# Modulation products among the projection units, and the norms of one attention inside the other

### What does this kernel compute?

```python
h = rms_norm(x, g_attn); proj = h @ w_in            # dq dk dv sq sk sv, 512 columns each
dq, dk = rms_norm per head                           # 4 heads, 2 x 64 columns
w = softmax(q1 k1 + bias) - lam * softmax(q2 k2 + bias); o_da = rms_norm(w @ dv) * g
# stick-breaking, 8 heads: a = exp(log_sigmoid(z) + sum over s<j<t of log_sigmoid(-z_j)), s < t
o_sb = rms_norm(a @ sv)
x = x + concat(o_da, o_sb) @ w_o
x = x + hier_moe(rms_norm(x))                        # 32 experts, w1, w3, w2: 201 MB of weights
...
mod = silu(c) @ w_ada + b_ada                        # second block; also for c_ctx; 6144 columns
```

### Which lines change?

The 12 modulation products move from the differential attention to behind the projection units 1 to 3, 5 to 7 and 9 to 14, each turned into columns within the next unit; their weights move in the order of loads accordingly. The norms of the stick-breaking output, their splits, and most of the differential output's norm work move into the turns of the differential attention. In the opening the squares alternate between ScalarE and VectorE, each row tile is transposed when it is ready, and the bias product comes behind unit 0. The stick-breaking columns lie in two groups instead of three, the second over two PSUM banks and handled by one instruction.

```diff
+    ADA_AT = {1: 0, 2: 1, 3: 2, 5: 3, 6: 4, 7: 5, 9: 6, 10: 7, 11: 8, 12: 9, 13: 10, 14: 11}
-    grp = [(0, 512), (512, 896), (896, 1280)]
-    blocks = [[0], [1], [2, 3]]
+    grp = [(0, 512), (512, 1280)]
+    SZ = [[P[3 * k], ps[:, 3 * k + 1:3 * k + 3, 0:384]] for k in range(2)]
+    blocks = [[0], [1, 2, 3]]
...
 def tensor(e):
-        (bias product, then the transposes for c, for k, once all rows are normed)
+        for k in range(4):
+            e.wait_ge(xn_act or xn_dve, ...)      # row tile k only
+            for c in range(8):
+                t = e.transpose(P[c][:, 128 * k:128 * k + 128], xn[:, k, 128 * c:128 * c + 128], ident)
+        def ada_product(b):
+            ...
+            for c in range(8):
+                m = mm(e, P[7][32 * (c % 4):32 * (c % 4) + 32, :], CS[:, c, :], w[:, c, :], c < 4, c >= 4)
+        def ada_turn(b):
+            e.wait_ge(ada_row, b + 1)
+            for j in range(4):
+                t = e.transpose(P[7][:, 128 * j:128 * j + 128], AD[b % 2][:, 128 * j:128 * j + 128], ident)
         for n in range(16):
...
+                    if c == 5 and n - 1 in ADA_AT:
+                        ada_turn(ADA_AT[n - 1])
                     m = three(...)
+            if n in ADA_AT:
+                ada_product(ADA_AT[n])
...
         for i in range(18):                       # differential attention
-            if i < 12: (modulation product i)
-            if 1 <= i <= 12: (its transposes)
+                if i in (2, 4, 6, 8):
+                    wo_norm((i - 2) // 2)
+                if i in (10, 14):
+                    turn_rows((i - 10) // 4)
...
-            if i >= 15:
-                wo_norm(i - 15)
-            if i in (14, 15, 17):
-                turn_rows((14, 15, 17).index(i))
+        turn_rows(2)
         out_projection(0)
-        wo_norm(3)
         turn_rows(3)
...
 def scalar(e):                                    # differential attention
+            if i in (3, 5, 7, 9):
+                so_norm((i - 3) // 2)
+            if i in (1, 3, 5, 7):
+                so_square(i // 2)
+            if i in (5, 7, 9, 11):
+                so_high((i - 5) // 2)
+            if i in (11, 15):
+                od_high(i // 4 - 2)
+            if i in (12, 14):
+                wo_high(i // 2 - 6)
-            (all of these from turn 14 on, most behind the last turn)
...
 def vector(e):
+            (in the projection units: ada_rows, the copy of a product, and ada_cols, its reduction)
+            if i in (4, 6, 8, 10):
+                so_gain((i - 4) // 2)
+            if i in (6, 8, 10, 12):
+                so_low((i - 6) // 2)
+            if i in (12, 16):
+                od_low((i - 12) // 4)
+            if i in (13, 15):
+                wo_low((i - 13) // 2)
-            (the copy and the reduction of a product; so_gain, so_low, wo_low behind the last turn)
```

More of the change, by code:

```diff
@@ L158, in body @@
     xn = B1[:, :].rearrange("p (t n) -> p t n", t=4)
-    junk = TMP[:, 0:1024]
+    junk, JX = TMP[:, 0:1024], TMP[:, 1024:2048]
     OHB = TMP[0:32, 3072:3712]
@@ L165, in body @@
     sv = B1[:, 2048:4096].rearrange("p (t n) -> p t n", t=4)
-    ZERO = ring[0:64, 4, 0:1024]
+    ZERO = B1[0:64, 0:1024]
+    ADA_AT = {1: 0, 2: 1, 3: 2, 5: 3, 6: 4, 7: 5, 9: 6, 10: 7, 11: 8, 12: 9, 13: 10, 14: 11}
+    SK_BANKS, DV_BANKS = (4, 5, 6, 3), (4, 5, 6, 3)
     UH, UL = ([again(f"{n}{k}", [128, 1024], "ring", SLOT * 3 + 2048 * k + a) for k in range(2)] for n, a in (("UH", 0), ("UL", 1024)))
@@ L176, in body @@
     ce = small[:, 0:16].rearrange("p (k r) -> p k r", r=2)
-    AD = [B2[:, 2048 + 512 * g:2560 + 512 * g] for g in range(3)]
+    AD = [TMP[:, 2048 + 512 * g:2560 + 512 * g] for g in range(2)]
     E = [[TMP[:, 1024 * k + 512 * j:1024 * k + 512 * j + 512] for j in range(2)] for k in range(3)]
@@ L189, in body, with two @@
     off = [0, 512, 896, 1152]
-    grp = [(0, 512), (512, 896), (896, 1280)]
-    split = [(0, 512), (512, 896), (896, 1152)]
-    blocks = [[0], [1], [2, 3]]
+    grp = [(0, 512), (512, 1280)]
+    SZ = [[P[3 * k], ps[:, 3 * k + 1:3 * k + 3, 0:384]] for k in range(2)]
+    def two(t, g):
+        return t.rearrange("p (b n) -> p b n", b=2) if g else t
+    split = [(0, 512), (512, 1152)]
+    blocks = [[0], [1, 2, 3]]
     odv = TO[:, 2048:4096].rearrange("p (g n) -> p g n", n=128)
@@ L284, in body @@
     SG = [TMP[:, 2048 + 512 * k:2560 + 512 * k] for k in range(2)]
-    items = [I["w_in"][m] for m in PROJ]
-    I_ADA = len(items)
-    items += [I["w_ada_2"][b] for b in range(12)]
+    items, I_PROJ, I_ADA = [], [], {}
+    for n in range(24):
+        if n % 4 == 0:
+            I_PROJ.append(len(items))
+            items.append(I["w_in"][PROJ[n // 4]])
+        if n in ADA_AT:
+            I_ADA[ADA_AT[n]] = len(items)
+            items.append(I["w_ada_2"][ADA_AT[n]])
+    ada_of = {i: b for b, i in I_ADA.items()}
     I_WO = len(items)
@@ L305, in body @@
     where, before, landed = [], [], []
-    line_up, count = [0, 1, 2], [0] * (NSLOT + 3)
+    line_up, count = [], [0] * (NSLOT + 3)
+    early = [0, 1, 2, 4, 1, 0, 2, 4, 0, 2, 1, 4, 2, 1, 0, 4, 1, 2, 1, 2]
     for i in range(len(items)):
-        line_up = {I_EXP + 1: [4], I_EXP + 4: [3], I_EXP + 5: [NSLOT + 2, NSLOT + 1, NSLOT]}.get(i, []) + line_up
-        if i == I_ADA:
-            line_up = [1, 2, 0]
+        if i < I_EXP:
+            line_up = [early[i]]
+        if i == I_EXP:
+            line_up = [0, 4, 1, 2, 3, NSLOT + 2, NSLOT + 1, NSLOT]
         if i == I_IN2:
@@ L342, in body @@
         sem(n) for n in ("prm_in", "cst_in", "ohb_in", "brow_out", "tbr_in", "zero_out"))
+    x_sq, xs_act = sem("x_sq"), sem("xs_act")
     eps_set, zero_set, x_rstd, xn_act, xn_dve, qg_set, brow_mm, brow_cp = (
@@ L369, in body @@
         sem(n) for n in ("go_dve", "go_pe", "go_act", "ov_dve", "ov_pe", "ov_act", "ov_w1", "ov_w3", "ov_w2", "ov_y", "ov_step", "ov_done"))
-    spent = x_in + [prm_in, cst_in, ohb_in, brow_out, tbr_in, zero_out, eps_set, x_rstd, xn_act, xn_dve, qg_set, brow_mm, brow_cp,
+    spent = x_in + [prm_in, cst_in, ohb_in, brow_out, tbr_in, zero_out, eps_set, x_rstd, x_sq, xs_act, xn_act, xn_dve, qg_set, brow_mm, brow_cp,
                     xT_mm, hT_hi, hT_lo, proj_hi, proj_lo, proj_mm, dn_act, dn_mm, dqk_out, dv_out, sq_out, sk_out, sv_out,
@@ L396, in consumed @@
     def consumed(j):
-        if j < I_ADA:
-            return proj_lo, 4 * j + 4
+        if j in ada_of:
+            return ada_mm, ada_of[j] + 1
         if j < I_WO:
-            return ada_mm, j - I_ADA + 1
+            return proj_lo, 4 * I_PROJ.index(j) + 4
         if j < I_EXP:
@@ L444, in sync @@
             e.dma_start(X[:, t, :], I["x"][0, 128 * t:128 * t + 128, :]).then_inc(x_in[t], 16)
-        for i in range(3):
+        e.dma_start(PRM[:, 0:N_PARAM], I["PRM"]).then_inc(prm_in, 16)
+        for i in range(4):
             load(i)
@@ L449, in sync @@
         e.wait_ge(brow_out, 16)
-        for i in range(3, I_ADA + 2):
+        for i in range(4, I_EXP):
             e.wait_ge(*consumed(before[i]))
@@ L457, in sync @@
         e.wait_ge(dn_mm, 8)
[L458 to L461, removed]
+        load(I_EXP)
         load(I_EXP + 1)
@@ L503, in gpsimd @@
     def gpsimd(e):
+        e.wait_ge(xT_mm, 8)
         e.memset(ZERO, 0.0).then_inc(zero_set, 1)
@@ L509, in gpsimd @@
         for i in range(9):
-            for g in (2, 1, 0):
+            for g in (1, 0):
                 if i < 8:
-                    e.wait_ge(sb_relu, 3 * i + 3 - g)
+                    e.wait_ge(sb_relu, 2 * i + 2 - g)
                     for c in blocks[g]:
@@ L515, in gpsimd @@
                 if i >= 1:
-                    e.wait_ge(sb_exp, 3 * (i - 1) + 3 - g)
+                    e.wait_ge(sb_exp, 2 * (i - 1) + 2 - g)
                     for c in blocks[g]:
@@ L558, in tensor @@
     def tensor(e):
[L560 to L565, removed]
-        e.wait_ge(cst_in, 16)
-        for c in range(8):
-            if c == 6:
-                e.wait_ge(brow_cp, 2)
-            for k in range(4):
-                t = e.transpose(P[c][:, 128 * k:128 * k + 128], xn[:, k, 128 * c:128 * c + 128], ident)
-            t.then_inc(xT_mm, 1)
+        e.wait_ge(cst_in, 16)
+        for k in range(4):
+            if k == 2:
+                e.wait_ge(xn_act, 1)
+            else:
+                e.wait_ge(xn_dve, (1, 2, 0, 3)[k])
+            for c in range(8):
+                t = e.transpose(P[c][:, 128 * k:128 * k + 128], xn[:, k, 128 * c:128 * c + 128], ident)
+                if k == 3:
+                    t.then_inc(xT_mm, 1)
+        def ada_product(b):
+            w = slot(I_ADA[b], 8, 512)
+            if b:
+                e.wait_ge(ada_mod, 2 * b - 1)
+            else:
+                e.wait_ge(cs_set, 4)
+                e.wait_ge(brow_cp, 2)
+            e.wait_ge(slot_in[where[I_ADA[b]]], landed[I_ADA[b]])
+            for c in range(8):
```

(208 more changed lines are left out.)

### What does the profiler show before the change?

One profiled execution on the slowest core, in us unless ns is written; L12 is line 12 of the kernel. 1 busy time (PEld: TensorE's weight loads), 2 busy tenths in 40 slices (PEclk: granted clock), 3 DMA queues, 4 the chain that ended last, 5 costly groups with the idle time before them and its releaser, 6 DMA issues.

```text
span 1537.7 us, 16696 instructions
## 1 busy us (share of the span) xinstructions
PE 1434.8 (93%) x6918; PEld 910.6 (59%) x6918; DVE 526.2 (34%) x965; ACT 427.2 (28%) x725; POOL 33.0 (2%) x84
## 2 busy tenths in 40 slices
PE   6999998796999999998999879999999999999996
PEld 5877754484454445444454343555447888887885
DVE  3235557535311211121121045267344222223233
ACT  5237644512100000000200143156334222223222
POOL 0001100000000000000000021000000000000000
PEclk9999999698999999999999999999999999999998
DMA  7421069325699999999999751200004223212201
GB/s 293 135 89 55 1 256 427 165 107 221 273 426 429 427 427 428 427 399 409 394 403 416 286 195 59 79 28 1 0 0 181 93 110 110 89 75 110 83 0 55
DMA packets 30196, 313.87 MB, mean 204 GB/s; under 512 B 3908, under 2 KB 3908, under 8 KB 12456
## 3 DMA queue, kind: packets, MB, share of 16 engines
q1 hardware_dynamic: 22312, 295.06, 46.9%
q10 hardware_dynamic: 6656, 13.53, 2.8%
q0 software_dynamic: 1152, 4.19, 0.8%
HBM read 298.35 MB, written 14.43 MB: 203 GB/s over the span
## 4 chain that ended last, share of the span: by engine, by line
PE 79%; DMA 14%; DVE 3%; ACT 2%; issue 1%; POOL 0%; SPq 0%; ACTq 0%; DVEq 0%; POOLq 0%
PE ps L55 76%; DMA ring<-in_w 7%; DMA B<-in_w 3%; DMA ring<-in_w_ada 2%; PE ps L1061 2%; DMA X<-in_x 1%; PE ps L805 0%; DMA B<-yslots,SMI 0%; POOL B L524 0%; PE ps L571 0%; DVE TMP L1855 0%; DVE WL L1650 0%; DVE X L1653 0%; ACT WH L1559 0%; PE ps L768 0%
## 5 line engine op out<-in xcount | busy, mean ns | idle before, releaser
L55 PE MATMUL ps<-ring,B 128*64 128x512 f32 (+2 forms) x880 | 263.6, 600 | 16.4 <-DMA ring<-in_w 14.7
L55 PEld LDWEIGHTS ps<-ring,B 128*64 128x64 f32 (+1 forms) x880 | 88.2, 147 | 137.9 <-issue 133.6
L55 PE MATMUL ps<-B 128*64 128x512 f32 (+5 forms) x440 | 146.6, 562 | 7.7 <-DMA ring<-in_w 5.9
L55 PE MATMUL ps<-B,B 128*128 128x128 f32 (+1 forms) x1072 | 141.5, 293 | 3.9 <-DVE B L1910 3.9
L55 PE MATMUL ps<-XH,WH 128*128 128x512 f32 (+1 forms) x368 | 140.9, 383 | 1.3 <-DVE XL L1650 0.7
L55 PEld LDWEIGHTS ps<-B,B 128*128 128x128 f32 (+1 forms) x1072 | 123.4, 191 | 28.6 <-issue 24.2
L55 PE MATMUL ps<-XL,WH 128*128 128x512 f32 (+1 forms) x368 | 139.7, 380 | 0.0
L55 PE MATMUL ps<-XH,WL 128*128 128x512 f32 (+1 forms) x368 | 139.7, 380 | 0.0
L1559 ACT ACTIVATE WH<-ring 128x2048 fp32r<-128x2048 f32 x33 | 63.2, 1916 | 168.1 <-PE ps L55 168.1
L1650 DVE TENSOR_TENSOR WL<-ring,WH 128x2048 fp32r<-128x2048 f32 x33 | 75.7, 2293 | 95.4 <-ACT WH L1559 95.4
L1390 ACT ACTIVATE TMP<-ps 64x512 f32<-64x512 f32 x32 | 19.0, 595 | 238.1 <-PE ps L55 238.0
(11 more groups left out here) (293 smaller groups left out, 2012.2 us busy)
## 6 DMA issues: line engine op xcount, KB each, us to landing
ring<-in_w SPq DMA_DIRECT2D x65, 2048.0 KB, 16.9
B<-in_w SPq DMA_DIRECT2D x24, 2048.0 KB, 17.4
ring<-in_w_ada SPq DMA_DIRECT2D x12, 2048.0 KB, 12.6
ring<-in_w_gu SPq DMA_DIRECT2D x11, 2048.0 KB, 8.3
ring<-in_w_in SPq DMA_DIRECT2D x7, 2048.0 KB, 8.8
TO<-in_w SPq DMA_DIRECT2D x7, 2048.0 KB, 16.9
ring<-in_w_down SPq DMA_DIRECT2D x5, 2048.0 KB, 7.2
yslots<-TMP ACTq DMA_DIRECT2D x64, 128.0 KB, 9.2
```

The costliest lines, as they stand in the source:

```text
L55: return e.matmul(o, l, r, start=first, stop=last, skip_group_check=True)
```

### What were the times without the change?

| what | value |
|---|---|
| profiled execution, its own time | 1539.48 us |
| its span | 1537.7 us |
| busy: PE, DVE, ACT, POOL | 1434.8, 526.2, 427.2, 33.0 us |
| chain that ended last: PE, DMA, DVE, ACT | 79%, 14%, 3%, 2% |

### Did it help?

The kernel now needs 1.7% more time.

The changed kernel takes 1563.7 us (median of 4 runs, 1560.42 to 1570.95), the kernel before 1538.75 us beside it: a ratio of 1.0168 (95% interval 1.0139 to 1.0196), about 25 us slower. The profiled execution took 1565.7 us with a span of 1564.0 us, 26.3 us more than the 1537.7 us before.

A forecast was written before the change was run, and what follows sets the result against it. TensorE was taken to bound nearly everything up to the output projection, except the differential attention, where modulation loads fill the DMA queues. Terms: 30.1 - 2.5 - 10 - 22 = -4.4 us; predicted 1534.5 us, range 1522 to 1547.

The forecast's parts named there:

- the column groups cut ScalarE and VectorE work in a stage that TensorE bounds: 0: Stick-breaking attention: two column groups save ScalarE and VectorE work, but TensorE bounds the stage, so the time changes by 0.
- 30.1 us for twelve modulation products: Projection units: TensorE has no gap, so each product costs 1.92 us and its transposes 0.59 us, adding 30.1 us.
- 2.5 us for earlier transposes: Opening: transposes start as each row tile is ready, less about 1 us for the bias product; about 2.5 us back.
- -10 - 22 = -32 us: Differential attention, then bounded by VectorE, 57 us for 67 (-10); from 278 us through the output projection 48 for 70 (-22).
- The path to slower that was named: Differential attention stays at 67 us as the clock falls; 19 us of tail return: +8.6, 1547 us; slower by over 0.2%: 0.30.
- the rivals: Ways to a slower result; the forecast spelled out one, sparse TensorE work in the differential attention, +8.6 us.
- That the expert stage passes a shift on: Expert stage behind the output projection: it waits for weights, but its slots fill as before, so the shift passes through.

### Why was the prediction wrong?

The forecast was 1534.5 us, 4 us faster (its sum, -4.4 us, gives 1534.1 from 1538.5); the kernel took 1563.7 us, 25 us slower. The main cause is that TensorE now waits in the stick-breaking attention: with the columns in two groups, seven of the eight dq and dk projection units wait up to 1.9 us each, 13.5 us in all, for the multiply that empties their PSUM bank.

**The step that failed is "the column groups cut ScalarE and VectorE work in a stage that TensorE bounds: 0".** The stage became 18.6 us longer (94.3 to 112.9). The changed kernel with three groups again took 1547.15 us for 1563.7, and the kernel before with nothing but the two groups took 1560.2 us for 1538.95. The work did shrink, as the step said (ScalarE busy 61.1 us for 65.6, VectorE 46.4 us for 51.9). What it left out is what stands in that work's queues. While head i's columns pass through ScalarE, VectorE and GpSimd, TensorE fills its time with a dq or dk projection unit, and each of these must wait until the multiply of the head norm (the norm of each head of dq and dk) on VectorE has emptied the one PSUM bank that they all use. The multiply, and the logarithm and exponential that it needs, are queued behind the first group. With three groups that group is 384 columns wide, and from its first ScalarE instruction to the end of the multiply it takes 4.7 us (117.81 to 122.51 us in one turn of the kernel before); TensorE's other products last until 122.86, so there were 0.35 us to spare. With 768 columns it takes 6.5 us (151.81 to 158.3 us in one turn of the changed kernel). It also starts later in TensorE's work, as the scores of all three key blocks must be there first: TensorE had 4.6 us of other products left, until 156.45, where it had 5.05 before. That the place in the queue is the cause, and not the width, is shown by two runs: with two groups but the head norm ahead of the wide one, the stage is 94.3 us and the kernel 1548.06 us; with three narrow groups but the head norm one group later, the stage is 119.4 us and the kernel 1571.65 us. In the second the head norm also stands behind an exponential for which ScalarE waited up to 1.6 us, so its length is not due to the second group alone.

That ScalarE and VectorE work their queues strictly in order is what the Trainium skill states ("TensorE: Matmul & The Clock Gate", section "Architectural detail: the array is 16× 32×32, not 1× 128×128"). The traces agree: moving the head norm's two ScalarE instructions and one VectorE instruction ahead of the wide group in program order was enough to bring the stage from 112.9 to 94.3 us.

Of the 18.6 us, 13.5 are these gaps. The other 5.1 us show as more busy time of TensorE (99.4 us for 94.2). Most of that goes with the clock. Five pieces of the same 30 products lie in the stage; the two in which the granted clock had fallen (0.73 and 0.84 from 157 to 165 us, 0.62 from 233 to 237 us) took 8.85 and 8.86 us, the others 7.24 to 7.26, which makes 3.2 us. The remaining 1.9 us, under 0.3 us for each of the seven waits, were not taken apart.

**Opening and projection units, forecast 30.1 us for twelve modulation products less 2.5 us for earlier transposes, +27.6 us: measured +33.3.** The price of a product was right (forecast 2.51 us, measured 8.00 - 5.44 = 2.56, 30.7 for twelve), and so was it that TensorE has no gap there to hide it in. The opening was wrong. Transposing each row tile when it is ready finished the transposes earlier (17.1 us, before 21.5), but the first unit began only 1.0 us earlier, because ScalarE's first weight split now stands ahead of its reads of the transposes, and its weights landed at 17.3 us. The bias product then cost 1.24 us on the path, and the first modulation product waited 1.7 us for the conditioning vector, which VectorE prepared behind the bias copies and two weight splits, the second of which began 3.5 us after VectorE was free, as ScalarE's half of it came late. This is read from the trace; no run isolated it.

**Differential attention down to the output projection, forecast -10 - 22 = -32 us: measured -27.8** (137.1 to 109.3 us). The forecast divided the two at 278 us, when two of the 16 turns' products were still to come. Counted to the same product, the attention took 58.2 us (263.25 to 321.47) for 66.7 before (211.27 to 277.93), forecast 57 for 67, and the tail to the end of the last output unit 51.1 us for 70.4, forecast 48 for 70. So the tail gave 2.6 us less than said and the attention 1.6 us less; both sizes came near. VectorE, which was to bound the attention, was busy for only 45.2 of the 58.2 us, and TensorE for 43.7. With the modulation products gone, TensorE has nothing to do between a turn's transposes and its product but wait for ScalarE's copy of them: 6.2 us in 9 waits, against 1.5 us in 3 in the kernel before, with 3.8 us in 3 waits for another ScalarE result and 3.5 us in 3 for VectorE besides. The granted clock there was 0.83 for 0.98 before. Which of these holds the attention at 58 us was not tried.

**The path to slower that was named is not the one that came.** It supposed that in an attention with sparse TensorE work the clock falls, that the attention stays at 67 us and that the first output units are slow. The clock did fall within the attention, to 0.50 from 313 to 328 us, but the attention still became shorter, and the last seven output units ran in 38.1 us at clock 1.00, for 41.2 us at 0.93. The stick-breaking stage was not among the rivals at all.

**That the expert stage passes a shift on held**: the end of the output projection moved by 24.2 us and the span by 26.3 us, the router adding 1.1 us.

Without the two groups the rest of the change still loses 8 us (1547.15 for 1538.95). In its profile 33 us are spent in front of the stick-breaking attention, and 29 come back behind it up to the end of the output projection. The modulation products move from a stage in which TensorE ran beside full DMA queues and a busy VectorE to one in which it has no gap. This too is read from the stages; no run moved the modulation products alone.

### What carries over to other kernels?

Before instructions of an in-order engine are merged or widened, list what is queued behind them and who waits for it. A stage that one engine bounds without a gap stays so only as long as the filler's own release comes in time, and the slack may be well under a microsecond a turn: here it was 0.35 us. If something that frees a buffer for the bounding engine stands behind the widened work, move it ahead, even if its own engine then stands idle in front of it: here VectorE waited 21.3 us ahead of the multiply that was moved, and the kernel became 15.6 us shorter. Work moved out of a stage with several limits into one with a single limit costs its full price there, and may give back less than its price where it was: here 30.7 us against the 8.4 us by which the attention became shorter, though norms moved into it at the same time.

### What did the runs show of the hardware?

- One ScalarE instruction that reads 2 x 384 columns over two PSUM banks takes 0.812 us, and two of 384 columns take 2 x 0.486 us; from SBUF 0.844 us against 2 x 0.523 us. The fixed part of an instruction is thus some 0.16 to 0.20 us. The Trainium skill puts a ScalarE instruction between SBUF operands at 224 cycles and one a column, at 1.2 GHz ("VectorE: DVE Perf Modes", section "The TRN2 errata — SBUF-src ops pay a fixed extra latency per instruction"). An estimate from that page is 0.83 us for 768 and 0.51 us for 384 columns, and the trace agrees within 4%.
- TensorE's clock went from 2.4 GHz towards 1.2 GHz in a stage where no wait for another engine was longer than 1.9 us: the granted clock was 0.73 from 157 to 161 us and 0.84 from 161 to 165 us, right behind such a wait, and 0.62 from 233 to 237 us, while at the other five of the seven waits it stayed at 1.00. In the differential attention it was 0.50 from 313 to 328 us, with TensorE busy for 4.30 of the 5 us from 313 to 318 us and for 3.06 of the 5 us before.
